# The prompt's inputs loaded once by rows and turned on TensorE, in a retention and short-convolution step

## The edit

The two loads of the same inputs become one. The host lays the rows out as four quarters of the features, each 128 partitions by 3 groups of rows by 512 features (768 KB, padded), and each quarter is loaded ahead of one of the first four weight parts into `x_by_rows`. TensorE turns a quarter, 12 transposes, into four banks of PSUM, from where ScalarE and VectorE make the keys' high and low halves. The four banks are one tensor, two of them shared with key sums, one each with `turned` and `misc`; a quarter is turned after the high products of the quarter before, once the low half of that one is made. The identity comes in a load of its own on ScalarE's queue. The later load by rows at chunk 14 is gone.

```diff
+QUARTERS = KT // KPC
...
-            xk_raw = sb("x_keys_raw", [4, KPC, NK], at=first)
...
-            x_n = sb("x_by_rows", [len(KEYS), D], at=first)
+            x_n = sb("x_by_rows", [QUARTERS, len(KEYS), D // QUARTERS], at=first)
...
-        k_bank = [ps(f"keys{i}") for i in range(4)]
         p_bank = [ps(f"product{i}") for i in range(2)]
-        t_bank, misc = ps("turned"), ps("misc")
+        late = ps("late", KPC)
+        k_bank = [ps(f"keys{i}") for i in range(2)] + [late[:, i, :] for i in range(2)]
+        t_bank, misc = late[:, 2, :], late[:, 3, :]
+
+        xk_turned = late[:, :, 0:NK]
...
-                    if q < 4:
-                        sp.dma_start(xk_raw[:, q, :, :], xk[q]).then_inc(xk_in[q], 16)
+                    if q < QUARTERS:
+                        sp.dma_start(x_n[:, q, :, :], x_quarters[q]).then_inc(xn_in[q], 16)
...
-                    sp.dma_start(con[:, :], consts).then_inc(con_in, 16)
-                if n == 14:
-                    for t, (k0, rows) in enumerate(KEYS):
-                        sp.dma_start(x_n[0:rows, t, :], x_rows[k0:k0 + rows, :]).then_inc(xn_in, 16)
+                    sp.dma_start(con[:, P:], consts[:, P:]).then_inc(con_in, 16)
...
+            act.dma_start(con[:, 0:P], consts[:, 0:P]).then_inc(ident_in, 16)
             act.dma_start(xq[:, :, :], xq_in).then_inc(xq_in_s, 16)
...
-                    if q < 4:
-                        act.wait_ge(xk_in[q], 16)
-                        act.copy(xkh[:, KPC * q:KPC * q + KPC, :], xk_raw[:, q, :, :]).then_inc(xk_h, 1)
+                    if q < QUARTERS:
+                        act.wait_ge(xk_t, q + 1)
+                        act.copy(xkh[:, KPC * q:KPC * q + KPC, :], xk_turned).then_inc(xk_h, 1)
...
-                    if q < 4:
+                    if q < QUARTERS:
                         dve.wait_ge(xk_h, q + 1)
                         cs = slice(KPC * q, KPC * q + KPC)
-                        TT(xkl[:, cs, :], xk_raw[:, q, :, :], f(xkh[:, cs, :]), ALU.subtract).then_inc(xk_l, 1)
+                        TT(xkl[:, cs, :], xk_turned, f(xkh[:, cs, :]), ALU.subtract).then_inc(xk_l, 1)
...
+                    if part == 0:
+                        turn_rows(0)
                     if hd == 0:
                         pe.wait_ge(xk_l, part + 1)
                     pe.wait_ge(w_h, part + 1)
...
                     x.then_inc(w_hu, 1)
+                    if part + 1 < QUARTERS:
+                        turn_rows(part + 1)
                     pe.wait_ge(w_l, part + 1)
...
+            def turn_rows(q):
+
+                pe.wait_ge(xn_in[q], 16)
+                if q == 0:
+                    pe.wait_ge(ident_in, 16)
+                else:
+                    pe.wait_ge(xk_l, q)
+                for i in range(KPC):
+                    for t, (k0, rows) in enumerate(KEYS):
+                        x = pe.transpose(xk_turned[:, i, k0:k0 + rows], x_n[0:rows, q, t, P * i:P * i + P], ident[0:rows, 0:rows])
+                x.then_inc(xk_t, 1)
...
-                pe.wait_ge(xn_in, 16 * len(KEYS))
...
-                        x = mm(out, x_n[0:rows, t, P * kb:P * kb + P], s_t[0:rows, t, :], start=(t == 0), stop=(t == len(KEYS) - 1))
+                        x = mm(out, x_n[0:rows, kb // KPC, t, P * (kb % KPC):P * (kb % KPC) + P], s_t[0:rows, t, :], start=(t == 0), stop=(t == len(KEYS) - 1))
...
+    def quarters(rows):
+
+        out = np.zeros((QUARTERS, P, len(KEYS), D // QUARTERS), np.float32)
+        for t, (k0, n) in enumerate(KEYS):
+            out[:, 0:n, t, :] = rows[k0:k0 + n].reshape(n, QUARTERS, -1).transpose(1, 0, 2)
+        return out
...
-            "xk": features(rows).reshape(P, 4, KPC, NK).transpose(1, 0, 2, 3),
-            "x_rows": rows,
+            "x_quarters": quarters(rows),
```

More of the change, by code:

```diff
@@ L172, in one, with hybrid_step @@
         return 1
-def hybrid_step(nc, w, xk, x_rows, xq_in, consts, s_in, y_t, s_own, s_out, cs_out):
+def hybrid_step(nc, w, x_quarters, xq_in, consts, s_in, y_t, s_own, s_out, cs_out):
     ctx = ExitStack()
@@ L182, in sem, with ps @@
             return ctx.enter_context(nc.semaphore(name))
-        def ps(name):
-            return ctx.enter_context(nc.psum_tensor(name, [P, 512], F32))
+        def ps(name, *banks):
+            return ctx.enter_context(nc.psum_tensor(name, [P, *banks, 512], F32))
         con = sb("constants", [C_W])
@@ L209, in hybrid_step @@
         t_sb = sb("conv_proj", [4, NQ])
-        with ExitStack() as first:
-            xk_raw = sb("x_keys_raw", [4, KPC, NK], at=first)
         p_sb = sb("product", [2, COLS])
@@ L295, in state_bank @@
             return k_bank[0] if hd % PAIR and b == 0 else p_bank[V_MOVING[hd] % 2]
-        con_in, xq_in_s, xn_in = sem("constants_in"), sem("x_own_in"), sem("x_rows_in")
-        xk_in = [sem(f"x_keys_in{c}") for c in range(4)]
+        con_in, ident_in, xq_in_s = sem("constants_in"), sem("identity_in"), sem("x_own_in")
+        xn_in = [sem(f"x_rows_in{c}") for c in range(QUARTERS)]
         w_in = [sem(f"w_in{s}") for s in range(SLOTS)]
         s_ld = [sem(f"state_in{s}") for s in range(2)]
-        xk_h, xk_l, xq_s = sem("x_keys_hi_made"), sem("x_keys_lo_made"), sem("x_own_split_made")
+        xk_t, xk_h, xk_l, xq_s = sem("x_keys_turned"), sem("x_keys_hi_made"), sem("x_keys_lo_made"), sem("x_own_split_made")
         w_h, w_l, w_hu, w_lu = sem("w_hi_made"), sem("w_lo_made"), sem("w_hi_used"), sem("w_lo_used")
```

## The computation

```python
proj = h @ w_in
q, k, v, g = jnp.split(proj, [RET_QK, 2 * RET_QK, 2 * RET_QK + RET_V], axis=-1)
q = rotary(q, pos) * RET_DK ** -0.5
k = rotary(k, pos)
scores = jnp.einsum('bhld,bhmd->bhlm', q, k) * dmask
out = jnp.einsum('bhlm,bhmv->bhlv', scores, v) + jnp.einsum('bhld,bhdv->bhlv', q, S) * q_decay[:, :, None]
...
x = layer_norm(alpha * x + (silu(g) * group_norm(y)) @ w_out)
proj = x @ w_conv_in
b_gate, c_gate, v, z = jnp.split(proj, 4, axis=-1)
...
x = layer_norm(alpha * x + (silu(z) * b_gate * conv3(c_gate * v)) @ w_conv_out)
```

## The kernel as it stood

| what | value |
|---|---|
| time, median of 3 runs (lowest, highest) | 762.78 us (758.61, 765.23) |
| span of the profiled execution, its slowest core | 748.2 us |
| spans of the eight cores | 738.8 to 748.2 us |
| PE, PEld, DVE, ACT busy | 665.0, 461.5, 611.5, 489.0 us |
| DMA moved in all; mean | 234.17 MB; 313 GB/s |
| loads of x_keys_raw; of x_by_rows; of constants | 4 of 560 KB; 2 of 768 and 1 of 704 KB; 1,159.5 KB |
| rate in 40 to 50 us | 338 GB/s |
| DMA share in 110 to 120 and 120 to 130 us | 0.79, 0.78 |
| first product of the keys | 10.75 us |
| 16 high products of the second key part | 15.25 to 17.29 us |

### Profiler output for the unedited kernel

How to read it: one execution, slowest core, us unless ns; L and a number is a source line. 1 busy time by engine, 2 the same in 40 slices (tenths; PEclk the granted TensorE clock), 3 DMA queues, 4 the chain that set the end, 5 groups by cost and what they waited for, 6 DMA issues and landing times.

```text
span 748.2 us, 10381 instructions; the slowest of 8 cores (738.8 to 748.2 us)
## 1 busy us (share of the span) xinstructions
PE 665.0 (89%) x3524; PEld 461.5 (62%) x3524; DVE 611.5 (82%) x893; ACT 489.0 (65%) x628; POOL 53.7 (7%) x42
## 2 busy tenths in 40 slices
PE   4899789998988999999997998979999997877785
PEld 4789568774666888777564986555644443333334
DVE  4778577889987789998888539889999998988985
ACT  4564547765756557677756435656979887877672
POOL 0020010022001220000022002100000000000000
PEclk9999989999998999999999999888999999999997
DMA  8999997999999979999999998999999999999990
GB/s 257 341 328 260 331 301 243 312 346 316 330 326 342 319 252 301 335 338 319 333 339 331 330 339 274 332 335 330 334 331 334 336 327 323 346 330 334 336 322 26
DMA packets 64310, 234.17 MB, mean 313 GB/s; under 512 B 7275, under 2 KB 7787, under 8 KB 63851
## 3 DMA queue, kind: packets, MB, share of 16 engines
q1 hardware_dynamic: 61811, 224.79, 91.9%
q10 hardware_dynamic: 2448, 8.73, 3.3%
HBM read 228.42 MB, written 5.08 MB: 312 GB/s over the span
## 4 chain that ended last, share of the span: by engine, by line
PE 50%; DMA 25%; DVE 13%; issue 7%; ACT 3%; POOL 2%; SPq 1%; DVEq 0%; POOLq 0%; ACTq 0%
DMA w_raw<-w 14%; PE product L904 13%; PE product L895 12%; DVE w_lo L550 8%; DMA w_raw_weighted<-w 5%; PE keys L1003 3%; PE keys L943 3%; DMA w_raw_rows<-w 3%; PE keys L944 3%; PE keys L949 3%; DMA w_raw_rotated<-w 3%; ACT w_hi L427 2%; PE turned L970 2%; PE product L1023 2%; POOL rstd L399 2%
## 5 line engine op out<-in xcount | busy, mean ns | idle before, releaser
L550 DVE TENSOR_TENSOR w_lo<-w_raw,w_hi 128x1024 fp32r<-128x1024 f32 x291 | 345.2, 1220 | 50.6 <-ACT w_hi L427 47.1
L427 ACT CAST w_hi<-w_raw 128x1024 fp32r<-128x1024 f32 x291 | 296.9, 1050 | 107.7 <-DMA w_raw<-w 76.4
L904 PE MATMUL product<-w_lo,x_own_split 128*84 128x512 f32 x448 | 149.9, 416 | 23.5 <-DVE w_lo L550 22.0
L895 PE MATMUL product<-w_hi,x_own_split 128*84 128x512 f32 x448 | 146.8, 409 | 5.0 <-ACT w_hi L427 3.3
L904 PEld LDWEIGHTS product<-w_lo,x_own_split 128*84 128x84 f32 x448 | 59.4, 154 | 95.9 <-DVE w_lo L550 78.7
L550 DVE TENSOR_TENSOR w_lo<-w_raw_rows,w_hi 128x1024 fp32r<-128x1024 f32 x66 | 78.1, 1220 | 21.1 <-ACT w_hi L427 12.6
L895 PEld LDWEIGHTS product<-w_hi,x_own_split 128*84 128x84 f32 x448 | 65.7, 154 | 38.0 <-issue 6.7
L427 ACT CAST w_hi<-w_raw_rows 128x1024 fp32r<-128x1024 f32 x66 | 67.6, 1049 | 26.4 <-DMA w_raw_rows<-w 13.6
L943 PE MATMUL keys<-x_keys_hi,w_hi 128*128 128x280 f32 x256 | 68.9, 298 | 11.8 <-ACT w_hi L427 10.8
L399 POOL TENSOR_TENSOR rstd<-var_eps,minus_half 42x1 f32<-42x1 f32 (+1 forms) x10 | 34.2, 3415 | 551.6 <-DVE var_eps L667 284.5
L944 PE MATMUL keys<-x_keys_lo,w_hi 128*128 128x280 f32 x256 | 67.9, 294 | 0.0
(11 more groups left out here) (133 smaller groups left out, 726.2 us busy)
## 6 DMA issues: line engine op xcount, KB each, us to landing
w_raw<-w SPq DMA_DIRECT2D x291, 512.0 KB, 11.8
w_raw_rows<-w SPq DMA_DIRECT2D x66, 512.0 KB, 18.4
w_raw_weighted<-w SPq DMA_DIRECT2D x48, 512.0 KB, 18.4
w_raw_rotated<-w SPq DMA_DIRECT2D x11, 512.0 KB, 19.2
state<-s_in ACTq DMA_DIRECT2D x8, 512.0 KB, 8.6
s_out<-state ACTq DMA_DIRECT2D x8, 512.0 KB, 7.8
x_keys_raw<-xk SPq DMA_DIRECT2D x4, 560.0 KB, 10.7
x_by_rows<-x_rows SPq DMA_DIRECT2D x2, 768.0 KB
```

What stands on the lines that cost most here:

```text
L427: act.copy(w_hi[:, q % SPL, :], w_raw(q)).then_inc(w_h, 1)
L550: TT(w_lo[:, q % SPL, :], w_raw(q), f(w_hi[:, q % SPL, :]), ALU.subtract).then_inc(w_l, 1)
L895: x = mm(out, rows_of(k0 + k), wh[:, k, :], start=(k0 + k == 0), stop=False)
L904: x = mm(out, rows_of(k0 + k), wl[:, k, :], start=False, stop=(k0 + k == KPC * GROUP_CHUNKS[kind] - 1))
```

## Forecast, written ahead of the run

In the first 100 us TensorE and the weight-load queue were taken to set the pace in turns. A later start of 7.5 us, less 5.5 idle and 2 slow clock, gave about 0: 761.5 us, range 755 to 769.

## On the chip

Change in run time: +0.91%.

Over 20 runs of each the kernel took 769.13 us against 762.65 us before; the ratio is 1.0091 (95% interval 1.0071 to 1.0111), so +6.9 us. The prediction said 761.5 us with 769 as its upper end.

What follows compares the result with a forecast made beforehand.

Steps and rivals of the forecast that it cites:

- the sum: Whole kernel: +7.5 us start, -5.5 us idle time, -2 us slow clock, about 0; leaning 1 to 2 us below.
- a later start (+7.5 us): First query product: comes about 7.5 us after the 29.8 us of before, as the fourth quarter ends near 37 us.
- less idle time and less half clock afterwards (-7.5 us): 80 to 100 us: without starvation by the late load, 5 to 6 us of idle time and 2 us of slow clock return.
- The start: First four quarters: turn, cast, subtract and high products in series, about 6.5 us each, the first beginning near 14 us.
- A second step: Late load removed: it cost about 8 us of landing time; TensorE regains 5 to 6 us idle and 2 us slow clock.
- The rival: Strongest way to a slower end, 771 us: early waits lower the clock, late idle is not the loads'; over 1% slower 0.08.
- The first half: Early turns, in the way to 771 us: the waits among them pull the clock down.
- The second half: Late idle time, in the way to 771 us: it belongs to the scores' own chain, not to the loads.
- The saved bandwidth: Later stretches: savings of bandwidth go idle, since at 110 to 130 us the queue already waits for slots.

Runs made afterwards that it cites:

- first trace of after: Profiled execution of the kernel after, unchanged, from the result's runs: 766.76 us, longest span 764.6 us.
- the first two traces: First profiled executions of before and after, not like with like: before with span 748.2 us and no 0.81 clock level, after with 764.6 us and that level.

## Review

### Why the prediction was wrong, and what of it was right

**What failed: a term that the sum did not have.** The prediction set a later start (+7.5 us) against less idle time and less half clock afterwards (-7.5 us) and came to 761.5 us. Measured were 769.13 us against 762.65 us, a ratio of 1.0091 (its interval 1.0071 to 1.0111). The sum took for granted that TensorE's products run at full clock whenever it is full, since the trace of before showed nothing else. In the profiled execution of after they did not. The clock stood at 0.81 for 114 to 211 us on each core, first from 38 to 80 us on the slowest core, in the stretch where TensorE sets the pace; there eight low products of the keys took 1.15 us instead of 1.01 us and two products of Q 0.53 us instead of 0.46 us.

**The main cause, with its number.** The kernel after loses 0.9% because the chip of the result grants TensorE only 0.81 of its clock in many stretches, and after pays more for that than before does: about 5 to 6 us of the 6.9. The same two kernels on chips where the level at 0.81 is absent or rare gave 753.46 us in one run of after beside a median of 753.47 us, and ratios of 1.0007 (0.9981 to 1.0032) and 1.0033 (1.0013 to 1.0053). So 0.1 to 0.3% of the 0.9% are the change's own without that level (only the second interval excludes 1), and the remaining 0.6 to 0.8%, about 4 to 6 us, appear only in the set of runs that has 0.81 in many stretches. Between a trace of after without the level and the one with it, the first weighted inputs (the products of masked scores and inputs) moved from 106.8 to 111.5 us and the median of the core spans from 747.6 to 759.6 us. Before is also slower on that chip, 762.65 us against 752.45 to 753.59 us elsewhere (some 9 to 10 us), and after 769.13 us against 753.46 to 754.65 us (some 15 us): both pay, after pays about 5 to 6 us more. The record names no chip for the result's runs, and no trace of before exists for them, so that before ran at 0.81 there too is inferred from its time.

**That after pays more is also seen core by core.** On the other chips some cores were held to a mean clock of 0.90 to 0.945 while the rest had about 0.96. Such core spans of before averaged 754.9 us (32 of them) against 745.7 us for the others, +9.2 us; those of after 760.7 us (10) against 746.8 us, +13.9 us; those of after with the turns moved ahead of the high products 758.7 us (16) against 745.2 us, +13.5 us. The held groups have the same mean clock, 0.922 to 0.924. On the one chip with many of both, before lost 10.2 us and after with its turns moved 14.4 us. So a core at the same mean clock loses 4 to 5 us more in after, close to the 5 to 6 us of the result. The groups are small, and all but two of the spans have no trace that tells when the clock was low.

**Why it pays more** is argued, not shown. In before, TensorE stands idle for some 6 us between 80 and 100 us, about half of it because weights land late behind the late load by rows, and slower products can run into that idle time. After starts late and, at 0.81, is full until 100 us, so every slower product moves what follows. That a lower clock costs less where something else sets the pace has one case: two cores with 159 us at 0.81 from 517 us on, where the DMA engines are full, lost 4 us at most, while on the chip of the result the first stretches at 0.81, of 15 to 42 us, where TensorE sets the pace, stretched the way from the first product of Q to the first scores from 37.9 to 41.4 us. What is missing is a trace of before at 0.81.

The Trainium skill, "TensorE: Matmul & The Clock Gate", Part 1 (The HAM clock gate), describes a peak-current limiter that takes a whole die to 13/16 of the clock, 81.2%, once three of its cores run dense matmuls, and concludes that "an all-core kernel's matmuls run slower than in a single-core microbenchmark". The first trace of after agrees in the level (0.812 on all eight cores, during dense products), but there the cores of a die do not move together: cores 4 and 5 had 15 us of it from 41 us and again from 70 us, cores 6 and 7 from 40 us and from 63 us. The other traces limit it further. Of eleven traces of this kernel and its variants, all with dense products on all eight cores, nine have no such level at all, and in one only cores 0 and 1 have it, from 517 us, and not their whole die.

**The start: the right mechanism, the size partly by luck.** The prediction had turn, cast and subtract in series with the high products, 6.5 us for each quarter, and the first product of Q 7.5 us later, near 37 us. Measured were 34.9 us against 26.4 us, +8.5 us (35.3 against 26.1 us, +9.2 us, in the first two traces). Three terms were off and offset each other. The first quarter began at 12.0 us and not near 14; the rounds were 8.0, 5.86 and 5.86 us and not 6.5; and the 29.8 us that the 7.5 us were added to was not the first product of Q in before, which that core ran at 26.8 us, but a later piece of the chain, two products by a low half. The order of the work is part of the reason: with the turns of the next quarter put ahead of the high products the last round took 4.09 us and the first product of Q came at 31.1 us.

**A second step failed: the recovery came, but not from the cause that was named.** The prediction gave back 7.5 us between start and 100 us and laid it to the removal of the late load. Measured were 8.5 us late at the first product of Q and 0.5 us late at the first weighted inputs, so 8.0 us came back, and that the number fits is luck. With the late load kept in the kernel after, these inputs came at 107.9 us against 106.8 us, and the end at a ratio of 1.0005. So the slow start makes up nearly all of it by itself. The reading that fits is that weights land ahead while TensorE waits for its inputs, so that it does not starve when the load comes: it was busy for all of 60 to 85 us with the load in place, where before had 22.29 of 25 us. The late load has a price at the end only where the start is fast: the kernel before without it (its rows replaced by a constant) ran at a ratio of 0.9944 to before (0.9923 to 0.9965), 4.2 us less. Its price was also smaller than predicted: of TensorE's idle time from 80 to 100 us, 5.7 to 6.4 us by the median of the cores, it owned about 3 us and not 5 to 6, since 3.0 us stayed without it and 3.1 us in after. From there to the kernel after, at 1.0007 to 1.0033, the slow start and the turns take 0.6 to 0.9%. The change traded the one for the other; what the remaining 0.1 to 0.3% consist of was not taken apart.

**The rival came near the number, not by its mechanism.** The prediction's way to a slower end, 771 us, had waits among the early turns pull the clock down and the late idle time belong to the scores' own chain. The first half is not seen: no core of after has a granted clock below 1.0 between 18 and 38 us, where most of the turns run (for the time before there are no clock records; key products lie 0.23 us apart there in both kernels), and the lower level came later, with TensorE full. The second half is borne out for those 3 us.

**The saved bandwidth went idle, as forecast.** The kernel after reads 1.4 MB less (226.98 MB against 228.42), and without the 0.81 level its DMA share in 85 to 100 us was 0.82 where before had 0.99; with the late load kept it was 0.99 again at a ratio of 1.0005, so no time came of the difference.

**The sign that was there.** The profile of before had a span of 748.2 us beside runs of 762.78 us, a gap of 14.6 us. In each run that lists both, the time is 1.8 to 2.3 us above the longest span. So the trace came from an execution in a faster condition than those that were timed (the fastest of 20 took 758.61 us), and its rows could not show what held the timed runs back. The forecast carried this gap over unchanged.

### What to carry to other kernels

Compare the profiled span with the timed median before using a trace: where the gap (here 14.6 us) is larger than the usual distance from span to time (about 2 us here), something that the trace doesn't show lies in the timed runs, and a change that fills TensorE may meet it. Two delays on the way to the same work need not add: price each with the other present, since a late load that cost 4.2 us behind a fast start cost nothing measurable behind a slow one. When a producer on TensorE feeds a cast and a subtract that feed TensorE again, issue the next group of it ahead of the products that hide the round trip; here this cut the last round from 5.86 to 4.09 us and brought the fourth low half 4.0 us forward. Its worth at the end stayed below what the runs can tell (ratios to before of 0.9984 and 0.9958, both intervals with 1 in them).

### What the hardware showed that was not expected

- A third level of TensorE's clock, 0.81, in stretches of up to 42 us on all eight cores in the result's trace, and for 159 us on two cores of another chip, beside 1.0 and 0.5. It starts on pairs of neighbouring cores together, not on a whole die. Eight products of 280 columns took 1.15 us at that level against 1.01 us at 1.0.
- The same kernel differs between sets of runs: before took 752.45 to 753.59 us on three chips, 759.73 us on a fourth, where pairs of its cores were held, and 762.65 us in the result's set.
- While the late load by rows (groups of 96 and 88 rows) was landing between weight parts, from 60 to 70 us, the DMA engines were full and moved 260 GB/s, against 338 GB/s from 40 to 50 us.
